# Seven block products for eight in the down projection of a decoder's SwiGLU

### Which function is being tuned?

```python
def swiglu(x, w_gate, w_up, w_down):
    return (jax.nn.silu(x @ w_gate) * (x @ w_up)) @ w_down

# in run_trunk, for each layer i of DEPTH = 2, for prompt (1024 tokens) and samples (8 x 8 tokens):
...
        h = h + rmsnorm(y, norm_g[i, 1])
        h = h + rmsnorm(swiglu(rmsnorm(h, norm_g[i, 2]), w_gate[i], w_up[i], w_down[i]), norm_g[i, 3])
        h = h + jax.nn.sigmoid(h @ w_ple_gate[i]) * (p[i] @ w_ple[i])
```

### Which lines change?

Chunk groups 1 to 8 of the 11 (2048 of 2816 hidden rows) leave the old loop; groups 0, 9 and 10 stay in it (`CLASSIC`). The eight are two supers of 1024 hidden rows. In a super, hidden rows, output features and tokens are each halved (512, 512 and 544), and seven products of block sums give the four output blocks. The seven products are the outer loop (`STEPS`), the four chunks of 128 output features the inner one (`MPAIRS`), so a layer has 2 x 7 x 4 = 56 units of 24 matmuls on 272 tokens. GpSimd forms the sums of weight blocks and of token blocks (32 a super), ScalarE and VectorE split each form, and VectorE adds a unit's PSUM result to `both_sum` or blocks of `y`. Loads of the blocks are issued by SyncE; buffers, the ring of split forms and the semaphores are laid out anew.

```diff
...
-STAGES = [("in", 24, 24), ("out", 8, 8), ("ffn0", 8, 8), ("dn0", 22, 88), ("pp0", 2, 8),
-          ("pg0", 8, 8), ("k", 8, 8), ("q", 8, 8), ("v", 24, 6), ("o", 8, 8), ("ffn1", 8, 8), ("dn1", 22, 88), ("pp1", 2, 8), ("pg1", 8, 8)]
+STAGES = [("in", 24, 24), ("out", 8, 8), ("ffn0", 8, 8), ("dn0", 6, 24), ("pp0", 2, 8),
+          ("pg0", 8, 8), ("k", 8, 8), ("q", 8, 8), ("v", 24, 6), ("o", 8, 8), ("ffn1", 8, 8), ("dn1", 6, 24), ("pp1", 2, 8), ("pg1", 8, 8)]
...
+CLASSIC = (0, GROUPS - 2, GROUPS - 1)
+SUPERS, STEPS, MPAIRS, QK = 2, 7, 4, 4
+D_UNITS = SUPERS * STEPS * MPAIRS
+S_P1, S_P7, S_P6, S_P2, S_P5, S_P3, S_P4 = range(STEPS)
+FORM_ROUND = 4 * MPAIRS
+D_PAIRS = (3, 0, 1, 2)
+D_RING = 3
...
+    x1, x1_r = both("b_x1", [P, QK, HALF], B_X1)
+    x2, x2_r = both("b_x2", [P, QK, HALF], B_X2)
+    x3, x3_r = both("b_x3", [P, QK, HALF], B_X3)
+    wt = sb("b_wt", [P, QK, HALF], F32, B_WT)
+    tok_hi = [sb(f"tok_hi{i}", [P, QK, HALF], F32R, (A_XH, A_XL)[i]) for i in range(2)]
+    tok_lo = [sb(f"tok_lo{i}", [P, QK, HALF], F32R, (B_L0, B_L1)[i]) for i in range(2)]
+    TOKEN_RAW = (x1, wt, wt, x3, x1, x2, x3)
+    TOKEN_LOW = (tok_lo[0], tok_lo[1], tok_lo[0], tok_lo[1], x1_r, x2_r, x3_r)
+    a11, a21, a12, a22 = (sb(f"a_quad{i}", [P, QK, 512], F32, A_G + 8192 * i) for i in range(4))
+    DOWN_RAW = (a11, a21, a21, a12, a11, a12, a22)
...
+        def down_step(kl):
+            return kl // (STEPS * MPAIRS), kl // MPAIRS % STEPS, kl % MPAIRS
+        def down_bank(kl):
+            b = D_PAIRS[kl % 4]
+            return psum[:, 2 * b:2 * b + 2, 0:QUAD]
...
+                def down_loads():
+                    K = D_UNITS * layer
+                    for part in range(4):
+                        sp.wait_ge(hid_stored[part], 16 * GROUPS * (layer + 1) + KEY_PAGES * layer)
+                    sp.wait_ge(product_done, PRODUCTS * UNITS * (layer + 1))
+                    tokens(x1, 0, 0, 0, first_quads)
+                    quad(a11, 0, 0, 0, first_quads)
+                    tokens(x2, 0, 1, 1, second_quads)
+                    tokens(wt, 0, 0, 1, second_quads)
+                    quad(a21, 0, 1, 0, second_quads)
+                    tokens(x3, 0, 1, 0, fourth_quads)
+                    down(CLASSIC[1], 0)
+                    sp.wait_ge(acc_ready, NT * (BLK0[f"dn{layer}"] + C))
+                    quad(a22, 0, 1, 1, a22_landed)
+                    quad(a12, 0, 0, 1, fourth_quads)
+                    sp.wait_ge(d_done, K + 2)
+                    down(CLASSIC[1], 1)
+                    sp.wait_ge(d_done, K + MPAIRS * (S_P5 + 1))
+                    tokens(x1, 1, 0, 0, first_quads)
+                    quad(a11, 1, 0, 0, first_quads)
+                    sp.wait_ge(token_sum_made, sum_count(layer, 0, T4_AT[-1]))
+                    tokens(wt, 1, 0, 1, second_quads)
+                    sp.wait_ge(weight_sum, form_count(layer, 0, 3, MPAIRS - 1))
+                    quad(a21, 1, 1, 0, second_quads)
+                    sp.wait_ge(d_done, K + MPAIRS * (S_P3 + 1))
+                    tokens(x2, 1, 1, 1, second_quads)
+                    quad(a12, 1, 0, 1, fourth_quads)
+                    sp.wait_ge(d_done, K + MPAIRS * STEPS)
+                    quad(a22, 1, 1, 1, a22_landed)
+                    tokens(x3, 1, 1, 0, fourth_quads)
+                    hidden(1)
+                    hidden(2)
+                    sp.wait_ge(d_done, K + D_UNITS)
+                    down(CLASSIC[2], 0)
+                    down(CLASSIC[2], 1)
...
+                def weight_form(out, a, b, op, order, G, i, *waits):
+                    cs = slice(i * P, (i + 1) * P)
+                    for w in waits:
+                        pool.wait_ge(*w)
+                    G_TT(out[:, :, cs], a[:, :, cs], b[:, :, cs], op).then_inc(weight_sum, 1)
+                def token_form(out, a, b, op, c, *waits):
+                    for w in waits:
+                        pool.wait_ge(*w)
+                    G_TT(out[:, c, :], a[:, c, :], b[:, c, :], op).then_inc(token_sum_made, 1)
+                def down_sums(G):
+                    r, K = SUPERS * layer + G, D_UNITS * layer + STEPS * MPAIRS * G
+                    TQ = D_UNITS * layer + STEPS * QK * G
+                    quads = ((first_quads, FIRST0 + 32 * (r + 1)), (second_quads, SECOND0 + 48 * (r + 1)))
+                    for i in range(MPAIRS):
+                        weight_form(a21, a11, a21, ALU.subtract, 0, G, i, *quads)
+                        token_form(wt, x2, wt, ALU.subtract, i)
+                    for i in range(MPAIRS):
+                        token_form(wt, wt, x1, ALU.add, i, (token_lo, TOKEN0 + TQ + QK * S_P7 + i + 1),
+                                   (token_sum_made, sum_count(layer, G, T3_AT[i])))
+                        weight_form(a21, a22, a21, ALU.subtract, 1, G, i, (a22_landed, A220 + 16 * (r + 1)),
+                                    (weight_lo, WEIGHT0 + K + MPAIRS * S_P7 + i + 1),
+                                    (weight_sum, form_count(layer, G, 0, i)))
+                    for c in range(QK):
+                        token_form(x1, x2, wt, ALU.subtract, c, (token_sum_made, sum_count(layer, G, T2_AT[c])))
+                        token_form(x3, wt, x3, ALU.subtract, c, (token_lo, TOKEN0 + TQ + QK * S_P2 + c + 1))
+                    for i in range(MPAIRS):
+                        weight_form(a11, a11, a21, ALU.add, 2, G, i, (weight_sum, form_count(layer, G, 1, i)))
+                    for i in range(MPAIRS):
+                        weight_form(a12, a12, a21, ALU.subtract, 3, G, i, (weight_lo, WEIGHT0 + K + MPAIRS * S_P2 + i + 1))
+                for G in range(SUPERS):
+                    down_sums(G)
+                pool.wait_ge(d_done, D_UNITS * (layer + 1))
...
-                for g in range(GROUPS - 1):
-                    hi(dn0 + 2 * g + 1)
-                    hidden_high(g + 1)
-                    hi(dn0 + 2 * g + 2)
-                last_down(dn0 + 2 * (GROUPS - 1))
+                def down_high(kl):
+                    G, st, i = down_step(kl)
+                    r, K = SUPERS * layer + G, D_UNITS * layer
+                    if kl < 2:
+                        act_e.wait_ge(product_done, PRODUCTS * UNITS * (layer + 1))
+                    elif kl < D_RING + 2:
+                        act_e.wait_ge(acc_ready, NT * (BLK0[f"dn{layer}"] + C))
+                    else:
+                        act_e.wait_ge(d_done, K + kl - D_RING + 1)
+                    if st == S_P1:
+                        act_e.wait_ge(first_quads, FIRST0 + 32 * (r + 1))
+                    elif st == S_P2:
+                        act_e.wait_ge(fourth_quads, FOURTH0 + 32 * (r + 1))
+                    elif st == S_P4:
+                        act_e.wait_ge(a22_landed, A220 + 16 * (r + 1))
+                    else:
+                        act_e.wait_ge(weight_sum, form_count(layer, G, {S_P7: 0, S_P6: 1, S_P5: 2, S_P3: 3}[st], i))
+                    A(down_form(layer, kl)[0][:, :, :], DOWN_RAW[st][:, :, i * P:(i + 1) * P], ACT.Copy).then_inc(weight_hi, 1)
+                def token_high(step, c):
+                    G, st = step // STEPS, step % STEPS
+                    r = SUPERS * layer + G
+                    if step < 2:
+                        act_e.wait_ge(product_done, PRODUCTS * UNITS * (layer + 1))
+                    else:
+                        act_e.wait_ge(d_done, D_UNITS * layer + MPAIRS * (step - 1))
+                    if st == S_P1:
+                        act_e.wait_ge(first_quads, FIRST0 + 32 * (r + 1))
+                    elif st == S_P2:
+                        act_e.wait_ge(fourth_quads, FOURTH0 + 32 * (r + 1))
+                    elif st == S_P3:
+                        act_e.wait_ge(second_quads, SECOND0 + 48 * (r + 1))
+                    else:
+                        act_e.wait_ge(token_sum_made,
+                                      sum_count(layer, G, {S_P7: T3_AT, S_P6: T2_AT, S_P5: T1_AT, S_P4: T4_AT}[st][c]))
+                    A(tok_hi[step % 2][:, c, :], TOKEN_RAW[st][:, c, :], ACT.Copy).then_inc(token_hi, 1)
+                def down_supers():
+                    for c in range(QK):
+                        token_high(0, c)
+                        if c in (0, 1):
+                            down_high(c)
+                    for kl in range(D_UNITS):
+                        if kl + 2 < D_UNITS:
+                            down_high(kl + 2)
+                        if kl + MPAIRS < D_UNITS:
+                            token_high(kl // MPAIRS + 1, kl % MPAIRS)
+                        elif kl == D_UNITS - MPAIRS:
+                            act_e.wait_ge(d_done, D_UNITS * layer + 2)
+                            hi(dn0 + 2)
+                        elif kl == D_UNITS - MPAIRS + 2:
+                            hidden_high(1)
+                hi(dn0 + 1)
+                down_supers()
+                act_e.wait_ge(d_done, D_UNITS * (layer + 1))
+                hi(dn0 + 3)
```

(195 more changed lines are left out.)

### What does the profiler show before the change?

How to read it: one execution, slowest core, us unless ns; L and a number is a source line. 1 busy time by engine, 2 the same in 40 slices (tenths; PEclk the granted TensorE clock), 3 DMA queues, 4 the chain that set the end, 5 groups by cost and what they waited for, 6 DMA issues and landing times.

```text
span 2979.7 us, 52004 instructions
## 1 busy us (share of the span) xinstructions
PE 2932.0 (98%) x20753; PEld 2809.8 (94%) x20753; DVE 1923.5 (65%) x2738; ACT 1007.8 (34%) x1711; POOL 811.9 (27%) x697
## 2 busy tenths in 40 slices
PE   8999999999999999999999999999999999999999
PEld 8999999999999999999978887669999999999998
DVE  5444366877786677453436777763777778777672
ACT  4111244322221116242235654443532222211252
POOL 1000004666650001002214661110166666200111
PEclk9999999999999999999999999999999999999999
DMA  3111112222223221124367976962212222322212
GB/s 112 43 42 48 45 50 66 69 77 77 84 87 117 98 88 36 50 103 125 96 158 176 207 139 231 415 243 74 80 48 84 74 87 67 132 88 88 80 44 74
DMA packets 248723, 305.51 MB, mean 103 GB/s; under 512 B 21349, under 2 KB 186213, under 8 KB 248242
## 3 DMA queue, kind: packets, MB, share of 16 engines
q1 hardware_dynamic: 223922, 222.59, 23.4%
q0 software_dynamic: 24576, 79.77, 8.9%
HBM read 238.47 MB, written 47.07 MB: 96 GB/s over the span
## 4 chain that ended last, share of the span: by engine, by line
PE 80%; DVE 5%; ACT 2%; issue 2%; DMA 1%; POOL 0%; SPq 0%; DVEq 0%; ACTq 0%
PE psum L2897 20%; PE psum L2899 20%; PE psum L2898 19%; PE psum L3517 2%; PE psum L2923 2%; PE psum L3492 2%; PE psum L2917 2%; PE psum L2918 2%; PE psum L3477 1%; PE psum L3577 1%; PE psum L3478 1%; PE psum L3445 1%; PE psum L3637 1%; PE psum L3446 1%; PE psum L3447 1%
## 5 line engine op out<-in xcount | busy, mean ns | idle before, releaser
L1190 ACT ACTIVATE w_hi<-raw 128x1024 fp32r<-128x1024 f32 x118 | 125.0, 1059 | 619.5 <-DVEq L1918 302.3
L2897 PE MATMUL psum<-xs_hi,form_high 128*128 128x272 f32 x1152 | 332.6, 289 | 1.9 <-DVE form_low L2268 1.5
L2899 PE MATMUL psum<-xs_hi,form_low 128*128 128x272 f32 x1152 | 332.4, 289 | 0.0
L2898 PE MATMUL psum<-xs_lo,form_high 128*128 128x272 f32 x1152 | 331.9, 288 | 0.0
L2899 PE MATMUL psum<-hid_hi,w_lo 128*128 128x384 f32 (+1 forms) x1008 | 330.3, 328 | 0.0
L2897 PE MATMUL psum<-hid_hi,w_hi 128*128 128x384 f32 (+1 forms) x1008 | 329.9, 327 | 0.0
L2898 PE MATMUL psum<-hid_lo,w_hi 128*128 128x384 f32 (+1 forms) x1008 | 329.4, 327 | 0.0
L2417 DVE TENSOR_TENSOR y<-y,psum 128x384 f32<-128x384 f32 (+1 forms) x480 | 246.8, 530 | 118.2 <-PE psum L2899 117.8
L2917 PE MATMUL psum<-xs_hi,w_hi 128*128 128x384 f32 (+1 forms) x904 | 292.4, 328 | 0.0
L2918 PE MATMUL psum<-xs_hi,w_lo 128*128 128x384 f32 (+1 forms) x904 | 291.1, 327 | 0.0
L2897 PE MATMUL psum<-xs_hi,w_hi 128*128 128x384 f32 (+1 forms) x864 | 285.2, 330 | 1.0 <-DVE w_lo L1899 0.7
(11 more groups left out here) (397 smaller groups left out, 7118.2 us busy)
## 6 DMA issues: line engine op xcount, KB each, us to landing
v_page<-in_cache_v POOLq DMA_DIRECT2D x64, 512.0 KB, 8.5
kpage<-in_cache_k SPq DMA_DIRECT2D x60, 512.0 KB, 9.5
hid_scratch<-gbuf SPq DMA_DIRECT2D x88, 272.0 KB, 2.2
hid_raw<-hid_scratch SPq DMA_DIRECT2D x22, 1088.0 KB, 4.9
raw<-in_w_down SPq DMA_DIRECT2D x42, 512.0 KB, 6.0
pair<-in_w_gate SPq DMA_DIRECT2D x36, 512.0 KB, 4.2
pair<-in_w_up SPq DMA_DIRECT2D x36, 512.0 KB, 4.6
raw<-in_w_in SPq DMA_DIRECT2D x24, 512.0 KB, 3.5
```

What stands on the lines that cost most here:

```text
L1190: A(out[:, :], src[:, :], ACT.Copy).then_inc(hi_ready, 1)
L2897: M(out, wh, xh, start=first, stop=False)
L2898: M(out, wh, xl, start=False, stop=False)
L2899: return M(out, wl, xh, start=False, stop=last)
```

### What were the times without the change?

| | us |
|---|---|
| time, median of 3 (lowest, highest) | 2980.2 (2977.4, 2980.49) |
| profiled execution, its own time | 2981.35 |
| its span in the profile | 2979.7 |
| TensorE busy (matmul) | 2932.0 (98%) |
| VectorE busy | 1923.5 (65%) |
| ScalarE busy | 1007.8 (34%) |
| GpSimd busy | 811.9 (27%) |

### What did the forecast say?

TensorE was taken as the bound: 190 us of old matmuls become 170 us, 20 us a layer saved, less 13 us of waits, leaving 7 us a layer, 14 us in all: 2966 us, range 2941 to 2994.

### Faster or slower?

About level: a run takes 0.49% more time than it did.

| | before | after |
|---|---|---|
| time, median of 5 (lowest, highest), us | 2979.89 (2977.4, 2980.49) | 2995.17 (2994.28, 2997.27) |
| ratio after / before, 95% interval | | 1.0049 [1.0038, 1.0061] |
| span of the profiled execution, us | 2979.7 | 2993.5 |

A forecast was written before the change was run, and what follows sets the result against it.

The forecast's parts named there:

- TensorE's term: Down stages: 1344 new matmuls at 126.5 ns, 170 us a layer, replace 1152 taking 190 us; 20 us a layer saved.
- the 13 us a layer: Supers: charge for TensorE waiting on low parts and first loads, leaving 7 us of the 20 us saved a layer.
- VectorE's load: Down stage: VectorE's operations plus some 30 us for sixty-four sums, about 180 us a layer against TensorE's 170 us.
- What GpSimd takes from VectorE: Down stage: about 0.5 us per GpSimd instruction, taken from the gate stage; some 30 us for sixty-four sums.
- The load without sums: VectorE, per layer: 80 operations with PSUM, 57 us, and 136 on SBUF alone near 0.7 us, 95 us.
- a super's first three steps: First 36 us of a super: GpSimd needs 24 of 32 sums, 39 us, so TensorE waits for low parts.
- GpSimd's chain: First three steps of a super: 24 sums at 1.64 us each, 39 us against the steps' 36 us.
- the loads of the first super: Start of the first super: a wait for 5 MB, 19 us at 276 GB/s, under 24 us of group 0.
- The way in which it would end slower: Down stages: VectorE meets GpSimd in nearly every SBUF operation, 223 us a layer, about 3046 us at worst; slower 0.21.
- The 1.22 us: Time of one VectorE operation on SBUF alone beside a GpSimd at 64%, used for 136 operations in the slower case.

### Why was the prediction wrong?

**Main cause.** VectorE's operations with both inputs in SBUF and GpSimd's sums hold each other up, and VectorE then can't split the forms as fast as TensorE uses them. With every sum replaced by seven one-element additions behind the same waits and signals, GpSimd as busy as before, the kernel took 2938.4 us: 57 us less than the changed kernel's 2995.2 us and 43 us less than the kernel before.

**TensorE's term was right.** The forecast was 1344 matmuls at the 126.5 ns of the gate and up stage, 170 us a layer for the 190 us of before. Undisturbed they take 125.4 ns, 168.6 us. The gain of 20 us a layer is there and is paid away.

**The step that failed is the 13 us a layer that were charged for TensorE's waits.** Measured are 21 us of waits and 8 us at the lower clock, 29 us a layer, and 169 + 29 is more than 190. How the 13 us come about isn't said; ahead of them VectorE's load was put at 180 us a layer against TensorE's 170, as a mean over the stage. The mean hides where it lies: in the first five of a super's seven steps VectorE is busy 12 to 16 us a step for TensorE's 12, without a gap or nearly so in four of them, while the last two, with 10 to 11 us, have slack that nobody can use.

**VectorE's load came out close (185 us measured) by luck: two errors cancelled.** What GpSimd takes from VectorE was put too low, at 0.5 us per sum, 30 us a layer. The 134 SBUF operations rose from 0.72 us without sums to 1.06 us in the mean, 46 us a layer, 0.7 us per sum. The load without sums was put too high, at 152 us; it is 140 us. VectorE's operations overlap a little, so its busy time is less than the sum of their durations. The prediction added full durations for the load, and for the price per sum it set 334 full durations of 0.7 us against a busy time of 309 us, where the durations add up to 328 us.

**Where the waits come was partly right.** The prediction named a super's first three steps, for want of low parts. Of the 21 us, 8 come there, 3 in the fourth step and 10 in the fifth, just before which eight of GpSimd's weight sums start to run without a gap (962.6 to 976.4 us in the first super). Low parts are what TensorE waits for, but the reasons given for it were not right: GpSimd's chain needn't have been counted as a delay (a chain nearly as long, of one-element additions, costs nothing), and the loads of the first super cost no wait of TensorE over 0.5 us once the sums were left out.

**Left out: the order and the clock.** The prediction had no term for either. VectorE splits the next step's fourth token chunk in the last unit of a step, behind a weight subtraction that can take 1.8 us, and TensorE stops for it. With the chunks split one unit earlier, the same work took 2977.6 us, 18 us less, and no longer differs from before (0.9994 [0.9984, 1.0003]). And the waits let TensorE's clock fall to 1.2 GHz: with the waits filled with additional matmuls the clock stayed at 2.4 GHz and the time was 2987.4 us, 8 us less. These savings aren't additive, since VectorE's work stays.

**The way in which it would end slower was named and underrated.** There VectorE would meet GpSimd in nearly every SBUF operation, at 1.22 us each. It met it in 61 of 134, at 1.47 us. The 1.22 us was a mean over operations held up and not held up: the same subtractions of the gate and up stage before ran from 0.68 to 1.85 us, and the two ends, not the mean, were the prices to count with.

### What carries over to other kernels?

Before work is moved to GpSimd, count VectorE's operations with both inputs in SBUF in the same stretch, and price each sum by the pair: here 0.7 us of VectorE's time per sum besides GpSimd's own 1.3 to 1.8 us, whatever the size of VectorE's operation. A load close to the bound has to be set against it step by step and not as a mean over the stage, and in an in-order stream the operation that TensorE needs next must not stand behind one that may be held up. Waits of TensorE cost more than their length where they bring its clock down.

### What did the runs show of the hardware?

- The hold-up doesn't grow with VectorE's operation: a subtraction with both inputs in SBUF goes from 0.28 to 1.38 us at 128x128 and from 0.69 to 1.84 us at 128x512, while operations that take one input from PSUM stay at 0.71 us beside the same sums. GpSimd loses too: 1.36 us for a sum of 544 columns alone, about 1.8 us beside VectorE.
- The Trainium skill's page "SBUF — State Buffer", section "SBUF: two separate sides", states that VectorE and GpSimd share a port pair as an exclusive lock, held for the whole instruction, which VectorE also needs for an operation with two SBUF inputs beside a GpSimd operation that reads SBUF. The traces agree: VectorE's SBUF operations that start during a sum all end 0.55 to 0.62 us after it, a subtraction cut to a quarter of its columns pays the same 1.1 us as a full one, and the additions from PSUM pay nothing.
- One-element additions of GpSimd, 0.28 us each in the mean and one after the other, left VectorE's SBUF operations at 0.72 us. There GpSimd is the one that waits: beside such an operation an addition took 0.51 us, otherwise 0.19.
- TensorE's granted clock fell to 1.2 GHz four times in layer 0's units, for 20 us in all, with waits of up to 3.1 us at the starts of the steps; the first fall came after two waits of 1.6 and 1.7 us. With the waits filled by additional matmuls it didn't fall in either down stage.
